# TensorE's order of work in the expert stage: v rows of the group before, ahead of or behind the beats of a gap

## The chip, the cores and the metric

One core of a Trainium2 chip runs the whole program. The metric is the device time of one execution in microseconds (us). Before the change three runs took 2586.25, 2587.06 and 2589.85 us; the median is 2587.06 us.

## What is computed

Two streams of tokens, a context (`x_prompt`, 128 tokens) and a latent grid (`x_sample`, 256 tokens), pass through two trunk layers of width 1024 in f32. A layer is a norm with modulation, one input projection that feeds four mixers (short gated convolution, latent attention, retention, pooling), an output projection with a gated residual, and then a retrieval of experts (PEER), again with a gated residual. A last norm gives the outputs; the context's caches and retention states are returned too. The retrieval, cut to its core:

```python
top_s, sel = lax.top_k(cand, PEER_TOPK)             # 8 heads x 16 experts a token
eidx = jnp.take_along_axis(cidx, sel, axis=-1)
gates = jax.nn.softmax(top_s.astype(jnp.float32), axis=-1)
...
a = jnp.einsum('td,thkd->thk', xb, u_tab[eb])       # one dot a pick with its u row
coef = gb.astype(xb.dtype) * jax.nn.gelu(a)
return jnp.einsum('thk,thkd->td', coef, v_tab[eb])  # weighted sum of the v rows
```

Every token has 128 picks, and for each a u row and a v row of 1024 f32 numbers (4 KB) are gathered from tables in HBM.

## The kernel before, in words

**Tiles and groups.** The tokens stand in six tiles of 128, tile 0 to 5: the context in layer 0, the grid's two in layer 0, then the same three in layer 1. For each tile the expert stage goes through 128 picks in 32 groups of four (`G`, `NG`). One pick is one indirect DMA for u and one for v, each of 128 rows of 4 KB (0.5 MB). There are six slots for u rows and six for v rows (`U_SLOTS`, `V_SLOTS`).

**One group.** VectorE (L2077 to L2087) makes four dots of the tile's hidden states with u rows (L2081), then adds those v rows of group i-1 that are its own (L2074), and multiplies gates and activations into `coef` (L2086). ScalarE (L1556 to L1570) makes the gelu between dots and `coef` (L1559), and then, for each row that is TensorE's, a diagonal matrix of the coefficients (L1570). TensorE (L1180 to L1192) adds the other v rows into two PSUM banks: a row is a product of its diagonal with the v row, 128x512 twice, which the profile shows as four matmuls (L1190). It does the rows of group i-1 at its entry for group i. GpSimd (L2163 to L2171) issues the gathers in a fixed order, the u row of pick n and the v row of pick n-4; a u fetch waits for the dot that frees its slot, a v fetch for the added row that frees its slot (L2143 to L2151).

**Gaps and beats.** All the other work is cut into beats (`beats`, L101), one entry per step of a stage such as `in` (input projection), `mla`, `ret`, `pool` (mixers), `out` (output projection), `ln`, `q` and `score` (queries and scores for the experts), `topk`, `modrow` and `modcol` (modulation of layer 1), `gatey` and `finish`. `along` (L384) deals them to the gaps ahead of the groups of a tile: gap i stands ahead of group i, and gaps 1 to 29 can hold beats. A planner's loads (`loads`, L161) set how many beats a gap gets, and from them `shares` (L205) says how many of a group's four v rows VectorE adds; the rest are TensorE's. A gap full of TensorE beats has three rows on VectorE and one on TensorE, a gap of top-k beats none and four.

**One order for all engines.** `schedule` writes one list, ORDER, of beats and entries `("groups", t, i, i + 1)`. Every engine walks through it and takes its own part of each beat: TensorE at L1205, ScalarE at L1584, VectorE at L2099, SyncE (the weight loads) at L823. Since each engine's queue is in order, TensorE in the kernel before does the beats of gap i, then the rows of group i-1, then the beats of gap i+1. Semaphores pass data on: a beat's PSUM bank is filled (`bank_filled`) and freed (`bank_free`); a row waits for `v_landed` and `diag_built` (L1186, L1188) and gives `v_free`. Weights come in blocks of up to 2 MB into two slots; a load waits until the last beat of the block two before it has filled its bank (L803).

The waits of one row on TensorE, and the walk that the change touches:

```python
pe.wait_ge(v_landed[pick % V_SLOTS], 16 * (pick // V_SLOTS + 1))
pe.wait_ge(diag_built, n)
...
for stage, i, *more in ORDER:
    if stage == "groups":
        groups(i, *more)
        continue
```

Of the kernel before, what the change touches and what calls it, by code (L numbers as in the profile page):

```python
# [48 lines left out]
NG = PICKS // G  # L49
# [160 lines left out]
def weight_blocks(stage):  # L210

    kind, *a = stage
    if kind == "modrow":
        yield ("w_mod", a[0], [(512 * a[1], 512)], ("modrow", *a))
    elif kind == "in":
        m = a[0]
        last = PROJ[m][-1]
        yield ("w_in", LAYER[m], [(OFF_MLA, LAT)], ("zm", last))
        yield ("w_in", LAYER[m], [(0, 512)], ("wide", m, "conv", last))
        yield ("w_in", LAYER[m], [(512, GROUP_W), (OFF_POOL, GROUP_W)], ("wide", m, "mixed", last))  # L220
        yield ("w_in", LAYER[m], [(OFF_RET, 512)], ("wide", m, "qk", last))
        yield ("w_in", LAYER[m], [(OFF_RET + 512, 512)], ("rvg", last))
    elif kind == "out":
        for b in range(2):
            yield ("w_out", LAYER[a[0]], [(512 * b, 512)], ("mix", TILES[a[0]][-1], b))
    elif kind == "q":
        for b in range(2):
            yield ("peer_w_q", LAYER[a[0]], [(512 * b, 512)], ("qp", a[0], 4 * b + 3))
# [251 lines left out]
def plan():  # L480

    ring, taken = 6, 2
    order = schedule()
    bank, place, blocks, value, total = {}, {}, [], {}, {}
    uses, at, size = [0] * ring, 0, ring
    for what, i, *_ in order:
        if what == "groups":
            if size == ring:
                size, at = ring - taken, 0
            continue  # L490
        for key in beats(what)[i][1]:
            bank[key] = (at, uses[at])
            place[key] = len(place)
            uses[at] += 1
            at = (at + 1) % size
        if i == 0:
            blocks += list(weight_blocks(what))
            for name, key in announced(what):
                total[name] = total.get(name, 0) + 1
                value[name, key] = total[name]  # L500

    blocks.sort(key=lambda b: place[b[3]])
    return ring, taken, uses, order, bank, blocks, value


def hybrid_step(nc, a, c, outs):

    y_prompt, y_sample, new_ckv, new_krope, new_state = outs
    RING, TAKEN, USES, ORDER, BANK, BLOCKS, VALUE = plan()
    WSLOTS = 2  # L510
    block_at = {}
# [4 lines left out]
    for n, (_, _, cols, _) in enumerate(BLOCKS):  # L516
        per_slot[n % WSLOTS] += 16 * len(cols)
        landed_at.append(per_slot[n % WSLOTS])

    with ExitStack() as ctx:  # L520
# [200 lines left out]
        def beat_of(i, stage, running, body, *args):  # L721

            if i == 0:
                running[stage] = body(*args)
            if running[stage] is None:
                assert len(beats(stage)) == 1, stage
            else:
                assert next(running[stage], "over") is None, stage
                if i == len(beats(stage)) - 1:
                    assert next(running[stage], "over") == "over", stage  # L730
# [63 lines left out]
        def _(sp):  # L794
# [28 lines left out]
            for stage, i, *_ in ORDER:  # L823
                if stage == "groups" or i:
                    continue
                if stage == ("keys", 1):

                    sp.wait_ge(picked_ready, nth("picked", (2, 1)))
                    sp.wait_ge(mixed_ready, nth("mixed", TILES[1][-1]))
                    layer_constants(1)  # L830
                if stage == ("finish", 3):

                    sp.wait_ge(y_conv_ready, nth("y_conv", 3))
                    sp.dma_start(normf, a["norm_f"].partition_broadcast(P)).then_inc(normf_landed, 16)
                for what, layer, _, last in weight_blocks(stage):
                    while n <= block_at[what, layer, last]:
                        weight(n)
                        n += 1
# [3 lines left out]
        def _(pe):  # L842
# [335 lines left out]
            def groups(t, lo, hi):  # L1178

                def group(i, first, last):  # L1180
                    rows = [r for r in range(G) if not on_vector(PICKS * t + G * i + r)]
                    for r in rows:
                        pick = PICKS * t + G * i + r
                        n = tensor_rows(pick)

                        pe.wait_ge(v_landed[pick % V_SLOTS], 16 * (pick // V_SLOTS + 1))  # L1186

                        pe.wait_ge(diag_built, n)  # L1188
                        for b in range(2):
                            mm = pe.matmul(ysum[:, b, :], diag[:, (n - 1) % DIAGS, :], vbuf[:, pick % V_SLOTS, 512 * b:512 * b + 512],  # L1190
                                           start=first and r == rows[0], stop=last and r == rows[-1], skip_group_check=True)
                        mm.then_inc(v_free, 1)  # L1192

                if lo <= 1 < hi:
                    if t:

                        pe.wait_ge(y_taken, nth("y_taken", t - 1))
                    group(0, True, False)
                for i in range(max(lo - 1, 1), hi - 1):
                    group(i, False, False)  # L1200
                if hi == NG:
                    group(NG - 1, False, True)

            running = {}
            for stage, i, *more in ORDER:  # L1205
                if stage == "groups":
                    groups(i, *more)
                    continue
                kind, *n = stage
                if kind == "start":  # L1210
                    beat_of(i, stage, running, start, *n)
                elif kind == "modrow":
                    beat_of(i, stage, running, modrow, *n)
                elif kind == "modcol":
                    beat_of(i, stage, running, modcol, *n)
                elif kind == "keys":
                    beat_of(i, stage, running, keys, *n)
                elif kind == "ln":
                    beat_of(i, stage, running, ln, *n)
                elif kind == "in":  # L1220
                    beat_of(i, stage, running, project, *n)
                elif kind == "mla":
                    beat_of(i, stage, running, mla, *n)
                elif kind == "ret":
                    beat_of(i, stage, running, ret, *n)
                elif kind == "pool":
                    beat_of(i, stage, running, pool_, *n)
                elif kind == "out":
                    beat_of(i, stage, running, out, *n)
                elif kind == "q":  # L1230
                    beat_of(i, stage, running, query, *n)
                elif kind == "score":
                    beat_of(i, stage, running, score, *n)
                elif kind == "gatey":
                    beat_of(i, stage, running, gatey, *n)
# [3 lines left out]
        def _(act):  # L1239
# [7 lines left out]
            def start(_):  # L1247
                act.wait_ge(bank_filled[slot("vec")], use("vec"))
                act.activation(cols[:, :], psum[slot("vec")][:, 0:VC + 96], ACT.Copy)\
                   .then_inc(bank_free[slot("vec")], 1)  # L1250
                act.wait_ge(bank_free[slot("vec")], use("vec") + 1)
                act.wait_ge(cond_padded, 1)
                act.activation(cond[:, 0:2 * DC].rearrange("p (k s) -> p s k", s=2), cols[:, 0:16].rearrange("p (s k) -> p s k", s=2), ACT.Silu)\
                   .then_inc(cond_ready, 1)
                act.wait_ge(cond_ready, nth("cond", 0))
# [985 lines left out]
```

## Time and profile before

| | us |
|---|---|
| median of three runs | 2587.06 |
| lowest, highest | 2586.25, 2589.85 |
| the profiled execution's own time | 2589.36 |
| its span (first to last instruction) | 2587.6 |
| TensorE matmul busy | 1896.0 (73%) |
| VectorE busy | 1691.5 (65%) |
| GpSimd busy | 1518.4 (59%) |
| ScalarE busy | 550.9 (21%) |
| bytes moved by DMA | 939.90 MB, 363 GB/s in the mean |

All times within the profile count from the span's start. The six expert stages begin at about 218 us and last to the end. Busy shares are means over stages with different limits, so the prediction reads them by stage. PE is TensorE, DVE is VectorE, ACT is ScalarE, POOL is GpSimd, L1190 is line 1190 of the kernel. In the order of time an instruction has its start, its duration, and in brackets how long its engine had been idle and what ended that.

### The profile page before, as it was taken

What the parts mean: (1) busy time and instruction counts of PE and PEld (TensorE: products, weight loads), DVE (VectorE), ACT (ScalarE), POOL (GpSimd) and SP (SyncE); (2) the same over time, 40 slices, a digit from 0 to 9 for tenths busy, and PEclk for the clock granted to TensorE, in tenths of its full rate; (3) what the DMA queues carried; (4) which work ended last, traced back from release to release, by engine and by line L of the source; (5) the groups of instructions that cost most, each with busy time, mean ns of one, the idle gap of its engine ahead of it and who ended that gap; (6) DMA issues with size and microseconds to landing.
All of it is one profiled execution on the core that took longest, in us unless ns stands there. A gap on an engine that the chain in (4) does not pass through costs nothing.

```text
span 2587.6 us, 19654 instructions
## 1 busy us (share of the span) xinstructions
PE 1896.0 (73%) x5402; PEld 858.3 (33%) x5402; DVE 1691.5 (65%) x3756; ACT 550.9 (21%) x1378; POOL 1518.4 (59%) x1562
## 2 busy tenths in 40 slices
PE   5778985786777555697767677677777777777776
PEld 2354443353232212243342233334422322222222
DVE  0327875777799655566779666677868887554454
ACT  1332223221121101212222122222211121111111
POOL 2004554656677534656656655556667777677774
PEclk8988987898999866897889988788989999999999
DMA  8756996999999999999999999789999999999998
GB/s 291 259 193 248 405 354 238 385 364 399 385 403 409 403 396 371 356 355 405 337 404 383 361 375 383 288 291 385 358 375 409 409 409 409 371 411 409 409 409 323
DMA packets 295971, 939.90 MB, mean 363 GB/s; under 512 B 30692, under 2 KB 44360, under 8 KB 295864
## 3 DMA queue, kind: packets, MB, share of 16 engines
q0 software_dynamic: 222496, 809.28, 80.7%
q1 hardware_dynamic: 71304, 127.38, 13.6%
q10 hardware_dynamic: 2064, 2.00, 0.2%
q8 instruction: 45, 0.74, 0.1%
q14 instruction: 62, 0.51, 0.1%
HBM read 936.55 MB, written 2.00 MB: 363 GB/s over the span
## 4 chain that ended last, share of the span: by engine, by line
DMA 28%; DVE 25%; PE 24%; POOL 10%; issue 7%; ACT 5%; SPq 1%; DVEq 0%; ACTq 0%; POOLq 0%
DMA vbuf<-in_peer_v_dram,eidx 12%; DVE ubuf L2081 11%; DMA ubuf<-in_peer_u_dram,eidx 9%; PE ysum L1190 8%; PE bank L922 5%; POOL vbuf L2138 5%; POOL ubuf L2138 5%; DMA wring<-in_w_mod_dram 4%; DMA wring<-in_w_in_dram 3%; DVE acc L2074 3%; PE bank L1156 2%; PE bank L1141 2%; SPq L819 1%; PE bank L865 1%; DVE scratch L1955 1%
## 5 line engine op out<-in xcount | busy, mean ns | idle before, releaser
L1190 PE MATMUL ysum<-vbuf,diag 128*128 128x512 f32 x2356 | 1205.7, 647 | 356.4 <-DMA vbuf<-in_peer_v_dram,eidx 238.5
L2081 DVE CUSTOM_DVE_ANT_0 ubuf<-ubuf,h_bank 128x1024 f32<-128x1024 f32 x768 | 910.2, 1219 | 383.1 <-DMA ubuf<-in_peer_u_dram,eidx 356.2
L2138 POOL DMA_INDIRECT ubuf<-in_peer_u_dram,eidx x768 | 741.5, 966 | 620.0 <-DVE dot L2081 255.7
L2138 POOL DMA_INDIRECT vbuf<-in_peer_v_dram,eidx x768 | 763.5, 994 | 399.0 <-issue 184.9
L1190 PEld LDWEIGHTS ysum<-vbuf,diag 128*128 128x128 f32 x2356 | 440.7, 202 | 1074.9 <-DMA vbuf<-in_peer_v_dram,eidx 560.3
L1559 ACT ACTIVATE act_dot<-dot 128x4 f32<-128x4 f32 x192 | 39.4, 205 | 1252.9 <-DVE dot L2081 1251.4
L2074 DVE SCALAR_TENSOR_TENSOR acc<-vbuf,coef,acc 128x1024 f32<-128x1024 f32 x173 | 221.9, 1283 | 66.0 <-DMA vbuf<-in_peer_v_dram,eidx 55.2
L1570 ACT ACTIVATE diag<-ident,coef 128x128 f32<-128x128 f32 x589 | 201.0, 393 | 251.2 <-DVE coef L2086 201.4
L922 PE MATMUL bank<-wring,hT 128*128 128x512 f32 (+1 forms) x432 | 200.3, 621 | 30.4 <-DMA wring<-in_w_in_dram 24.0
L922 PEld LDWEIGHTS bank<-wring,hT 128*128 128x128 f32 x432 | 87.6, 205 | 137.9 <-issue 102.8
L865 PE MATMUL bank<-wring,cond 128*32 128x512 f32 x320 | 57.5, 854 | 62.5 <-DMA wring<-in_w_mod_dram 56.6
L1156 PE MATMUL bank<-hT,wring 128*128 128x256 f32 (+1 forms) x464 | 84.5, 345 | 12.1 <-ACTq L1319 12.1
L1141 PE MATMUL bank<-wring,hT 128*128 128x512 f32 x192 | 85.1, 597 | 0.0
L1156 PEld LDWEIGHTS bank<-hT,wring 128*128 128x128 f32 x464 | 76.0, 201 | 22.3 <-ACTq L1319 12.7
L1953 DVE MAX8 scratch<-scratch 128x8 f32<-128x128 f32 (+1 forms) x144 | 36.6, 323 | 47.4 <-ACTq L1535 46.6
L2086 DVE TENSOR_TENSOR coef<-act_dot,gates 128x4 f32<-128x4 f32 x192 | 30.9, 161 | 55.6 <-ACT act_dot L1559 55.6
L2081 DVE DVE_READ_ACCUMULATOR2_ANT dot<- 128x1 f32 x768 | 63.1, 82 | 0.0
L1668 DVE TENSOR_TENSOR modc<-bank,cols 128x8 f32<-128x8 f32 x22 | 3.7, 167 | 88.3 <-PE bank L876 88.2
L900 PE MATMUL bank<-ident,xn 128*128 128x128 f32 x84 | 15.2, 334 | 54.1 <-DVE xn L1720 46.8
L1141 PEld LDWEIGHTS bank<-wring,hT 128*128 128x128 f32 x192 | 36.9, 192 | 46.5 <-issue 46.5
L1559 ACT ACT_TABLE_LOAD x35 | 44.9, 1283 | 5.8 <-DVE xn L2057 3.8
L1955 DVE FIND_INDEX8 scratch<-scratch 128x8 uint32<-128x128 f32 (+1 forms) x144 | 44.5, 329 | 0.0
(267 smaller groups left out, 1285.3 us busy)
## 6 DMA issues: line engine op xcount, KB each, us to landing
wring<-in_w_mod_dram SPq DMA_DIRECT2D x24, 2048.0 KB, 18.6
wring<-in_w_in_dram SPq DMA_DIRECT2D x12, 2048.0 KB, 19.9
wring<-in_w_out_dram SPq DMA_DIRECT2D x8, 2048.0 KB, 19.3
wring<-in_peer_w_q_dram SPq DMA_DIRECT2D x8, 2048.0 KB, 18.7
ubuf<-in_peer_u_dram,eidx POOLq DMA_INDIRECT x768, 9.0
vbuf<-in_peer_v_dram,eidx POOLq DMA_INDIRECT x768, 9.1
wring<-in_w_in_dram SPq DMA_DIRECT2D x8, 1024.0 KB, 13.4
wring<-in_w_in_dram SPq DMA_DIRECT2D x4, 1664.0 KB, 11.4
```

Source lines behind the costliest of these rows:

```text
L865: mm = pe.matmul(ps[g:g + 32, :], cond[:, 2 * k:2 * k + 32], w[:, k, :], start=(k < 4), stop=(k >= 4))
L922: mm = pe.matmul(ps[:, 0:n], hT[:, k, span([t])], w[:, k, 0:n], start=(k == 0), stop=(k == DC - 1))
L1141: mm = pe.matmul(ps[:, :], yT[:, k, cc], w[:, k, :], start=(k == 0), stop=(k == DC - 1))
L1156: mm = pe.matmul(ps[:, 0:T], w[:, k, P * i:P * i + P], hT[:, k, span(TILES[m])], start=(k == 0), stop=(k == DC - 1))
L1190: mm = pe.matmul(ysum[:, b, :], diag[:, (n - 1) % DIAGS, :], vbuf[:, pick % V_SLOTS, 512 * b:512 * b + 512], start=first and r == rows[0], ...
L1559: act.activation(act_dot[:, :], dot[:, :], ACT.Gelu_apprx_tanh).then_inc(gelu_done, 1)
L1570: act.activation(diag[:, (n - 1) % DIAGS, :], ident[:, :], ACT.Copy, scale=coef[:, i % 2, r:r + 1]).then_inc(diag_built, 1)
L1953: each(lambda k: dve.max(vals[k][:, 0:8], src[k]))
L1955: each(lambda k: dve.max_index(idx[k][:, 0:8], vals[k][:, 0:8], src[k]))
L2074: dve.scalar_tensor_tensor(out=acc[:, :], in0=vbuf[:, n % V_SLOTS, :], scalar=coef[:, i % 2, r:r + 1], in1=acc[:, :], op0=ALU.mult, op1=AL ...
L2081: dve.tensor_tensor_reduce(ubuf[:, n % U_SLOTS, :], ubuf[:, n % U_SLOTS, :], h2_bank[:, :, :].rearrange("p b n -> p (b n)"), 1.0, 0.0, ALU ...
L2138: pool.indirect_dma_start(buf[:, n % slots, :], None, rows, bass.IndirectOffsetOnAxis(eidx[:, t % 2, p:p + 1], 0))\
```

## The change

TensorE alone walks through another order, made from ORDER by a new function. For entries with `lo` over 1 the entry stands ahead of the beats that were dealt to its gap; gap 1 of each tile and everything outside the gaps stay as they were. So TensorE does the rows of group i-1, then the beats of gap i. The other engines, the assignment of PSUM banks and the split of v rows keep the old order.

```diff
+def tensor_order(order):
+
+    got, beside, within = [], [], False
+    for entry in order:
+        if entry[0] != "groups":
+            (beside if within else got).append(entry)
+            continue
+        _, t, lo, hi = entry
+        if lo > 1:
+            got += [entry] + beside
+        else:
+            got += beside + [entry]
+        beside, within = [], hi < NG
+    return got + beside
...
             running = {}
-            for stage, i, *more in ORDER:
+            for stage, i, *more in tensor_order(ORDER):
                 if stage == "groups":
                     groups(i, *more)
                     continue
```

## Rows read from the trace of the kernel before

**Rows 1.** Busy time by stage: stretch, its length, busy by engine, PEclk, DMA share, GB/s.

```profile
360.00:456.00 96.00, 63.16 (x256) 35.17 (x256) 61.82 (x112) 32.03 (x74) 46.36 (x48) 0.80 0.74 266
456.00:556.00 100.00, 78.23 (x273) 48.76 (x272) 69.49 (x101) 19.94 (x48) 62.99 (x60) 0.90 0.95 365
1640.00:1720.00 80.00, 51.69 (x204) 29.02 (x205) 50.57 (x91) 26.48 (x60) 34.59 (x36) 0.76 0.70 248
```

**Rows 2.** Order of time, VectorE, tile 5: `coef` of two groups in a row.

```profile
2303.26 0.16 DVE L2086 TENSOR_TENSOR coef<-act_dot,gates 128x4 f32<-128x4 f32 x1 [0.27 <-ACT act_dot L1559]
...
2313.50 0.16 DVE L2086 TENSOR_TENSOR coef<-act_dot,gates 128x4 f32<-128x4 f32 x1 [0.27 <-ACT act_dot L1559]
```

**Rows 3.** Order of time, TensorE, output projections of tile 0 (gaps 18 and 19).

```profile
462.30 1.88 PE L1190 MATMUL ysum<-vbuf,diag 128*128 128x512 f32 x4
464.02 7.03 PE L1141 MATMUL bank<-wring,hT 128*128 128x512 f32 x16
473.34 2.83 PE L1190 MATMUL ysum<-vbuf,diag 128*128 128x512 f32 x4 [2.29 <-ACT diag L1570]
475.96 7.89 PE L1141 MATMUL bank<-wring,hT 128*128 128x512 f32 x16
```

**Rows 4.** The same stretch on VectorE: `coef` (L2086) and products (L1935).

```profile
456.59 0.15 DVE L2086 TENSOR_TENSOR coef<-act_dot,gates 128x4 f32<-128x4 f32 x1
...
462.60 0.69 DVE L1935 TENSOR_TENSOR pT<-bank,scratch 128x512 f32<-128x512 f32 x1 [5.86 <-PE bank L1141]
...
472.60 0.15 DVE L2086 TENSOR_TENSOR coef<-act_dot,gates 128x4 f32<-128x4 f32 x1
...
483.99 0.69 DVE L1935 TENSOR_TENSOR pT<-bank,scratch 128x512 f32<-128x512 f32 x1 [1.05 <-PE bank L1141]
...
495.32 0.15 DVE L2086 TENSOR_TENSOR coef<-act_dot,gates 128x4 f32<-128x4 f32 x1
```

**Rows 5.** VectorE: `coef` at the ends of the output gaps, tiles 0, 2 and 3.

```profile
507.96 0.15 DVE L2086 TENSOR_TENSOR coef<-act_dot,gates 128x4 f32<-128x4 f32 x1
...
1279.59 0.15 DVE L2086 TENSOR_TENSOR coef<-act_dot,gates 128x4 f32<-128x4 f32 x1
...
1305.33 0.16 DVE L2086 TENSOR_TENSOR coef<-act_dot,gates 128x4 f32<-128x4 f32 x1
...
1719.81 0.16 DVE L2086 TENSOR_TENSOR coef<-act_dot,gates 128x4 f32<-128x4 f32 x1 [1.29 <-ACT act_dot L1559]
...
1773.41 0.16 DVE L2086 TENSOR_TENSOR coef<-act_dot,gates 128x4 f32<-128x4 f32 x1
```

**Rows 6.** Gap 9 of tile 3: the query projection on TensorE, its copy on VectorE.

```profile
1602.18 1.45 PE L968 MATMUL bank<-w_uq,scratch 128*128 128x384 f32 x4
...
1605.99 0.56 DVE L1783 COPY scratch<-bank 128x384 f32<-128x384 f32 x1
```

**Rows 7.** Queries of tile 3: gaps 22 and 23 on TensorE, `coef` of group 22.

```profile
1786.74 10.52 PE L1156 MATMUL bank<-hT,wring 128*128 128x256 f32 x48
...
1798.82 10.52 PE L1156 MATMUL bank<-hT,wring 128*128 128x256 f32 x48
...
1799.42 0.15 DVE L2086 TENSOR_TENSOR coef<-act_dot,gates 128x4 f32<-128x4 f32 x1
```

**Rows 8.** TensorE, tile 0: the last v row of group 23, behind gap 24's scores.

```profile
566.72 1.98 PE L1190 MATMUL ysum<-vbuf,diag 128*128 128x512 f32 x4 [2.10 <-DMA vbuf<-in_peer_v_dram,eidx]
```

**Rows 9.** Tile 3: `coef` of group 13, and TensorE's first beat of gap 14 (pooling).

```profile
1673.23 0.22 DVE L2086 TENSOR_TENSOR coef<-act_dot,gates 128x4 f32<-128x4 f32 x1 [0.27 <-ACT act_dot L1559]
...
1678.07 0.43 PE L1096 MATMUL bank<-band,zp 128*64 128x128 f32 x2
```

**Rows 10.** Who waited for whom, whole span: us in total, times, longest.

```profile
POOL vbuf L2138 <- PE ysum L1190: 180.0, 160, 13.0
...
PE ysum L1190 <- ACT diag L1570: 83.4, 24, 8.1
```

**Rows 11.** TensorE, tile 2: input projection right after a wait for weights.

```profile
1134.32 9.88 PE L922 MATMUL bank<-wring,hT 128*128 128x512 f32 x16 [6.08 <-DMA wring<-in_w_in_dram]
```

## The prediction, made from the above alone

> **What bounds the kernel now.** I read the busy time by stage first, then the order of time on single engines, then the sums of waits. No single engine is full. In the stretch with the output projections of tile 0 (456 to 556 us) the DMA engines are busy for 95% of the time, at 365 GB/s; in two stretches of mixer beats only for 74% and 70%, with TensorE and VectorE busy for about two thirds: there they wait for each other [rows 1]. Where no beats are dealt, one group follows the other at 10.24 us (two starts of the `coef` multiply, 2303.26 and 2313.50), so that each of a group's eight rows (four u, four v) takes 1.28 us of DMA time [rows 2]. The expert stage runs at the pace of the gathers, and the beats in the gaps are meant to vanish inside it. They can because TensorE works ahead: in the order of before it does the beats of gap i without waiting for group i-1. The output projection of gap 18 of tile 0 ran at 464.02, 8.6 us before the `coef` of group 17 started at 472.60, and VectorE took up its result right behind [rows 3, 4].
>
> **What the change moves.** It removes, adds and reprices no instruction; it moves TensorE's v rows of group i-1 from behind the beats of gap i to ahead of them, for every gap from 2 on. A row waits for its v row to land and for its diagonal, and the diagonal for `coef` of group i-1. So a wait is added: everything TensorE does in gap i now queues behind `coef` of group i-1. Behind it wait ScalarE's evictions of that gap (and, behind those, the gelu of group i), and VectorE's beats of that gap (and, behind those, the dots of group i). What ran side by side becomes one chain: coef, diagonal, rows, gap, eviction or product, dots, coef. The queues that the rows move past: POOL's fetches wait for freed v slots and get them sooner; SP's weight loads wait for the last beat of an older block and so start later.
>
> 86 gaps hold TensorE beats that are moved. Each class is priced by one gap.
>
> *Output projections, 10 gaps (17 to 20 of tile 0, 16 and 17 of tile 2, 17 to 20 of tile 3).* From the start of `coef` to the first matmul of a ready row 0.74 us (472.60 to 473.34); the row 1.72 (462.30 to 464.02); the projection 7.03; 0.1 to VectorE; then product, addition, four dots, three added rows up to `coef`: 10.00 (462.60 to 472.60) [rows 3, 4]. Sum 19.6 us, for seven such gaps. Three have a second row on TensorE (3.4 instead of 1.7) and a norm in the VectorE part (11.33, from 483.99 to 495.32): 22.7 [rows 4]. All ten now take 51.37 + 25.74 + 53.60 = 130.7 us, `coef` to `coef` [rows 4, 5]; new 7 x 19.6 + 3 x 22.7 = 205.3. Cost **+75**. This is the surest term, since the product stands first in VectorE's part of the gap.
>
> *Mixer gaps up to the scores, 17 gaps (7 to 12 of tile 0, 10 to 13 of tile 2, 6 to 12 of tile 3).* In gap 9 of tile 3 the query projection ran at 1602.18, and VectorE copied it at 1605.99, its first instruction after `coef` of group 8 [rows 6]. With three rows first the copy comes 0.74 + 3 x 1.72 + 1.45, or 7.4 us later. Twelve gaps have two to four rows; I take 5.8, since in some of them TensorE's part waits for ScalarE anyway. Five have one row, of which the same sum leaves 3.9; with the work that ran ahead of `coef`, 4.5. Cost 12 x 5.8 + 5 x 4.5 = **+92**, with bounds of 17 x 2.5 (a row and its lead alone) and 17 x 7.4.
>
> *Queries and second norms, 9 gaps.* TensorE is dense here, 12.08 us from one gap's beats to the next's (1786.74 to 1798.82). New: 0.74 + 1.72 + 10.52 and what lies between the last matmul and `coef`, 2.16 (1797.26 to 1799.42): 15.1, or 3.1 more [rows 7]. Some of these gaps wait for gathers now; I take 2.7. Cost **+24**, bounds 0 and 30.
>
> *Scores, 3 gaps (24 of tile 0, 8 of tile 1, 10 of tile 4).* In the first the scores now come ahead of the rows of group 23, all four of which stand on TensorE, the last not before 566.72 for want of its v row [rows 8]; VectorE's top-k waits for the scores. With rows that land sooner four of them take 0.74 + 4 x 1.72 = 7.6, and scores and eviction some 2.5 more: 10. The second has three rows, 6; the third feeds only ScalarE, 2. Cost **+18**, bounds 8 and 26.
>
> *Mixers from the softmax on, 10 gaps.* Here it helps. In tile 3 the beats of gap 14 began at 1678.07, behind four rows; with those done in the idle time ahead of gap 13's beats, they need only `coef` (1673.23), diagonal and one row: 1675.7, or 2.4 sooner [rows 9]. Two such places: gain **-5**, bounds -10 and 0.
>
> *The other 37 (input projection, modulation, late norms, gates).* Input projection and modulation feed ScalarE and have a bound of their own in the weight blocks; gates feed nothing soon. Together **+10**, bounds -10 and +45 (a row's 1.7 us on some 26 of them).
>
> *Clock.* A row of four matmuls took 2.83 us instead of 1.88, and the projection behind it 7.89 instead of 7.03, after TensorE had been idle for 2.29 us [rows 3]: 1.8 us a gap. TensorE will now idle for some 10 us in each output gap and several in each query gap, so I add 19 x 1.8 = **+34**. In the mixers part of this is in the durations already; their stages have a mean granted clock of 0.76 to 0.80 [rows 1].
>
> *Given back.* Four times a stretch without TensorE beats follows. The long periods let the slots fill, so that it starts with rows in hand: 4 x 4 rows x 1.28 = **-20**, bounds -40 and 0.
>
> Sum: 75 + 92 + 24 + 18 - 5 + 10 + 34 - 20 = +228. On the profiled execution (2589.36 us round a span of 2587.6) that gives 2817; the median of the runs shown lies 2.3 below it, so **2815**.
>
> **What speaks against it.** POOL waited 180 us for rows on TensorE to free v slots [rows 10]. The change frees them sooner, in the input projections by some 10 us a gap. But there the DMA engines have work queued already, so the fetches would only queue.
>
> **A rule against the sum.** What the rows show is that a wait costs speed afterwards: 16 matmuls of the input projection took 9.88 us right after a wait of 6.08 us for weights [rows 11], against 7.03 for as many of the output projection [rows 3]. The Trainium skill (TensorE: Matmul & The Clock Gate, section "What's actually happening") says that the array's clock is gated to 1.2 GHz when idle and released to 2.4 GHz by activity. By that rule every gap behind a fresh wait would pay what the input projection paid, which is the third rival below.
>
> **The rivals.**
> 1. *Freed slots win, it gets faster.* The place is the mixer stages, the ones with idle DMA: 26% of 96 us and 30% of 80 us, together 49 us [rows 1]. If the sooner frees fill all of it and nothing else moves, 2538. For it: POOL's 180 us. Against: it decides only if gap beats come on average less than 0.6 us later (49 over 86 gaps), and the output gaps alone come 7 later.
> 2. *The slots absorb much of it.* Six u and six v slots hold 12 x 1.28 = 15 us of gathers; if each of some 12 runs of slow gaps gives back 11, or 132 instead of the 20 that I count, it is 2703. Against: within a run of slow gaps the chain sets each period, not the gathers, so that full slots give back once, at its end.
> 3. *The clock falls in all 39 gaps of the output, mixer, query and score classes.* 39 x 2.85 = 111 us instead of 34: 2892.
> 4. *Nothing to see*, since the gathers cover it: 2587. Against: VectorE's product waits for the projection in its own queue.
>
> **How the numbers follow.** Chances: forecast 0.69, first rival 0.04, second 0.12, third 0.12, fourth 0.03. Lower bounds all at once would leave about +50, upper ones about +370; neither is likely. The range, 2690 to 2905, takes in the points of the second and third rivals and leaves out their far sides, the first and the fourth. Faster by over 0.2% (about what a measurement of this kernel tells from no change) is the first rival with a little for luck in the sizes, 0.05; within it 0.03; slower 0.92.
>
> **What would show it.** TensorE's wait for diagonals, 83.4 us in 24 waits now [rows 10], rises to some 300 us in 80 or more. The four periods of gaps 17 to 20 of tile 0 grow from 51.4 us to about 82, each with VectorE idle for some 9 us ahead of its product. The DMA share in the output projections falls from 0.95 to about 0.7. POOL's wait for TensorE's rows shrinks. The last tile stays at 10.24 a group. I am wrong if output gaps stay under 14 us, or if the DMA share of the mixer stages rises.

## The result, and the profile after

The changed kernel takes **2876.11 us** (median of four, 2874.89 to 2879.79) beside 2586.65 for the kernel before: 1.1116 times as long, 95% interval 1.1102 to 1.1131. It is slower by 289.5 us, where 228 were forecast; 2876 lies inside the range of 2690 to 2905. The profiled execution took 2875.45 us, its span 2873.7. Lines of the changed kernel stand 16 below those of before (L1190 is now L1206, L2086 is L2102).

The sums of waits of the changed kernel, whole span (us in total, times, longest), beside [rows 10]:

```profile
POOL ubuf L2154 <- DVE dot L2097: 644.9, 155, 23.9
PE ysum L1206 <- ACT diag L1586: 554.7, 103, 13.4
...
DVE pT L1951 <- PE bank L1157: 133.7, 12, 14.0
...
POOL vbuf L2154 <- PE ysum L1206: 45.9, 106, 2.0
```

TensorE's wait for diagonals rose from 83.4 us to 554.7, VectorE's for the output projections (L1951, L1935 before) from 39.5 us in 8 waits to 133.7 in 12. GpSimd's wait for rows that free v slots fell from 180.0 to 45.9, as the change would have it. But that engine issues u and v fetches in one queue, and it now waits for the dots of VectorE instead (255.7 us before, 644.9 now). Sooner v slots alone did not bring the fetches sooner.

TensorE and VectorE in order of time, output projections of tile 0 (gaps 17 to 19), beside [rows 3, 4]:

```profile
516.11 1.96 PE L1206 MATMUL ysum<-vbuf,diag 128*128 128x512 f32 x4 [1.73 <-ACT diag L1586]
517.90 7.03 PE L1157 MATMUL bank<-wring,hT 128*128 128x512 f32 x16
535.80 3.75 PE L1206 MATMUL ysum<-vbuf,diag 128*128 128x512 f32 x4 [10.87 <-ACT diag L1586]
539.35 7.86 PE L1157 MATMUL bank<-wring,hT 128*128 128x512 f32 x16
```

```profile
515.37 0.16 DVE L2102 TENSOR_TENSOR coef<-act_dot,gates 128x4 f32<-128x4 f32 x1 [1.21 <-ACT act_dot L1575]
525.07 0.69 DVE L1951 TENSOR_TENSOR pT<-bank,scratch 128x512 f32<-128x512 f32 x1 [9.54 <-PE bank L1157]
...
535.07 0.15 DVE L2102 TENSOR_TENSOR coef<-act_dot,gates 128x4 f32<-128x4 f32 x1
547.31 0.69 DVE L1951 TENSOR_TENSOR pT<-bank,scratch 128x512 f32<-128x512 f32 x1 [12.09 <-PE bank L1157]
...
557.31 0.15 DVE L2102 TENSOR_TENSOR coef<-act_dot,gates 128x4 f32<-128x4 f32 x1
...
602.76 0.15 DVE L2102 TENSOR_TENSOR coef<-act_dot,gates 128x4 f32<-128x4 f32 x1
```

This is the chain that was forecast: `coef` at 515.37, the row at 516.11 (0.74 later), the projection at 517.90, VectorE's product at 525.07, next `coef` at 535.07. While TensorE multiplies, VectorE is idle for 9.54 us, and while VectorE works, TensorE is idle for 10.87. The gap takes 19.7 us. In the kernel before, VectorE took up the product of gap 18 right behind `coef` (472.60), without a wait:

```profile
472.79 0.69 DVE L1935 TENSOR_TENSOR pT<-bank,scratch 128x512 f32<-128x512 f32 x1
```

In the next gap of the changed kernel a new cost stands on top: the row takes 3.75 instead of 1.96 us, the projection 7.86 instead of 7.03, and the gap 22.2.

A mixer gap, gap 9 of tile 3, beside [rows 6]:

```profile
1805.00 8.24 PE L1206 MATMUL ysum<-vbuf,diag 128*128 128x512 f32 x12 [9.80 <-ACT diag L1586]
1813.08 1.46 PE L984 MATMUL bank<-w_uq,scratch 128*128 128x384 f32 x4
```

```profile
1804.26 0.15 DVE L2102 TENSOR_TENSOR coef<-act_dot,gates 128x4 f32<-128x4 f32 x1
1814.64 0.56 DVE L1799 COPY scratch<-bank 128x384 f32<-128x384 f32 x1 [10.22 <-PE bank L984]
...
1825.27 0.15 DVE L2102 TENSOR_TENSOR coef<-act_dot,gates 128x4 f32<-128x4 f32 x1
```

The copy comes 10.4 us after `coef`, 7.4 had been worked out: three rows take 8.1 us where three times 1.72 were reckoned. In the kernel before, the same three rows took 5.42 us, with no idle time ahead of them:

```profile
1606.63 5.42 PE L1190 MATMUL ysum<-vbuf,diag 128*128 128x512 f32 x12
```

The stages as sums (stretch, its length, busy by engine, granted clock, DMA share, GB/s), the output projections of tile 0 first, then the mixers of tile 3 from gap 10 on, beside [rows 1]:

```profile
515.00:603.00 88.00, 43.67 (x92) 18.78 (x92) 40.59 (x61) 8.77 (x23) 35.25 (x34) 0.76 0.70 254
1830.00:1925.00 95.00, 52.70 (x192) 27.91 (x190) 50.38 (x93) 18.95 (x45) 37.44 (x37) 0.77 0.61 213
```

The output stage, bound by gathers before (DMA share 0.95), is now at 0.70: TensorE and VectorE are each busy for half of it, one after the other. Where no beats are dealt, nothing changed; tile 5, VectorE, beside [rows 2]:

```profile
2742.77 0.16 DVE L2102 TENSOR_TENSOR coef<-act_dot,gates 128x4 f32<-128x4 f32 x1 [0.27 <-ACT act_dot L1575]
2753.01 0.16 DVE L2102 TENSOR_TENSOR coef<-act_dot,gates 128x4 f32<-128x4 f32 x1 [0.27 <-ACT act_dot L1575]
```

**Class by class.** Each trace has 192 starts of `coef`, so every gap has a length, `coef` to `coef`. Summed over the classes of the forecast, as differences to the kernel before; the last three columns belong to experiments below:

| class (gaps) | before, us | forecast, with clock | after | TensorE's wait alone | clock kept up | behind the first beat |
|---|---|---|---|---|---|---|
| output projections (10) | 130.7 | 75 + 18 | +88.5 | +68.2 | +74.7 | +0.7 |
| mixers up to the scores (17) | 228.1 | 92 | +131.3 | +56.1 | +97.3 | +59.7 |
| queries, second norms (9) | 139.7 | 24 + 16 | +24.1 | +9.1 | +15.1 | -6.7 |
| scores (3) | 36.8 | 18 | +18.4 | +4.0 | +18.5 | +0.4 |
| mixers from the softmax on (10) | 155.5 | -5 | +0.8 | -1.1 | +1.7 | +5.7 |
| input projection, modulation, late norms, gates (37) | 523.3 | 10 | +38.6 | +0.7 | +43.9 | +14.2 |
| the rest (gaps without TensorE beats, tile starts, the time to the first `coef`) | | -20 | -15.6 | -3.4 | -9.9 | -4.6 |
| sum, at the last `coef` | | +228 | +286.1 | +133.6 | +241.3 | +69.5 |

Each column is one profiled execution. Where a class kept the order of before, its sum still moved by up to 5.5 us from kernel to kernel (the mixers), so that differences of a few us in one class mean little.

### The profile page after: what moved, and what is told of

It reads as the page before. It is cut to its first block and busy times, and to the rows that moved or that the text cites. A ratio compares the mean times of both kernels' runs of the same rounds, so it can differ in the third digit from the quotient of the medians.

```text
span 2873.7 us, 19654 instructions
## 1 busy us (share of the span) xinstructions
PE 1925.4 (67%) x5402; PEld 865.9 (30%) x5402; DVE 1688.7 (59%) x3756; ACT 553.6 (19%) x1378; POOL 1535.0 (53%) x1562
## 5 line engine op out<-in xcount | busy, mean ns | idle before, releaser
L1206 PE MATMUL ysum<-vbuf,diag 128*128 128x512 f32 x2356 | 1264.2, 675 | 791.2 <-ACT diag L1586 554.7
L2154 POOL DMA_INDIRECT ubuf<-in_peer_u_dram,eidx x768 | 743.9, 969 | 1001.2 <-DVE dot L2097 644.9
L2154 POOL DMA_INDIRECT vbuf<-in_peer_v_dram,eidx x768 | 777.7, 1013 | 286.9 <-issue 194.0
L1206 PEld LDWEIGHTS ysum<-vbuf,diag 128*128 128x128 f32 x2356 | 460.2, 211 | 1539.9 <-issue 1015.9
L938 PE MATMUL bank<-wring,hT 128*128 128x512 f32 (+1 forms) x432 | 194.1, 605 | 23.7 <-DMA wring<-in_w_in_dram 17.9
L2102 DVE TENSOR_TENSOR coef<-act_dot,gates 128x4 f32<-128x4 f32 x192 | 31.1, 162 | 162.0 <-ACT act_dot L1575 162.0
L1951 DVE TENSOR_TENSOR pT<-bank,scratch 128x512 f32<-128x512 f32 x12 | 8.3, 691 | 133.7 <-PE bank L1157 133.7
L881 PE MATMUL bank<-wring,cond 128*32 128x512 f32 x320 | 48.1, 728 | 21.5 <-DMA wring<-in_w_mod_dram 15.2
```

The costliest lines, as they stand in the source:

```text
L881: mm = pe.matmul(ps[g:g + 32, :], cond[:, 2 * k:2 * k + 32], w[:, k, :], start=(k < 4), stop=(k >= 4))
L938: mm = pe.matmul(ps[:, 0:n], hT[:, k, span([t])], w[:, k, 0:n], start=(k == 0), stop=(k == DC - 1))
L2102: dve.tensor_tensor(coef[:, i % 2, :], act_dot[:, :], gates[:, t % 2, G * i:G * i + G], ALU.mult).then_inc(coef_done, 1)
L2154: pool.indirect_dma_start(buf[:, n % slots, :], None, rows, bass.IndirectOffsetOnAxis(eidx[:, t % 2, p:p + 1], 0))\
```

## The experiments

The theory to be tested: TensorE's beats ran a gap ahead of `coef`, the change takes that head start away, and each gap becomes one chain. Its rivals: freed slots take much of it back; the clock is a large part or none; the loss is not where the forecast put it.

### One class of gaps at a time

Five kernels have the new order in one class alone:

```diff
+OUT_GAPS = {(0, i) for i in range(17, 21)} | {(2, 16), (2, 17)} | {(3, i) for i in range(17, 21)}
+MIX_GAPS = {(0, i) for i in range(7, 13)} | {(2, i) for i in range(10, 14)} | {(3, i) for i in range(6, 13)}
+SOFT_GAPS = {(0, i) for i in range(13, 17)} | {(2, 14), (2, 15)} | {(3, i) for i in range(13, 17)}
+IN_GAPS = {(0, i) for i in range(2, 7)} | {(2, i) for i in range(2, 10)} | {(3, i) for i in range(2, 6)}
+MOD_GAPS = {(0, 28), (0, 29)} | {(1, i) for i in range(19, 28)}
+AHEAD = OUT_GAPS
...
-        if lo > 1:
+        if (t, lo) in AHEAD:
```

**Output projections alone.**

> The rows stand ahead of the beats in the ten output-projection gaps alone, everywhere else behind them as before. Lost lookahead (each gap becomes one chain, and pays where it stands): the ten gaps together take about 219 us instead of 131, as in the changed kernel, so 2587 + 80 to 95 = 2667 to 2682. Absorbed by the slots (a slow run of gaps is paid back by what follows): less than half of that, under 2630. Freed v slots: no gain is possible here, since the DMA engines are 95% busy; nothing under 2587.

2677.46 us, ratio 1.0351 (1.0332 to 1.037). The ten gaps grew by 92.0 us, no other class by more than 1.5. The profiled execution was the fastest of the four (2669.6 us), and its mixers came out 5.5 us shorter.

**Mixers up to the scores alone** (`AHEAD = MIX_GAPS`).

> The rows stand ahead of the beats in the seventeen mixer gaps up to the scores alone. Lost lookahead: 359 us instead of 228 in these gaps, as in the changed kernel, so 2587 + 115 to 140 = 2702 to 2727. If the forecast's price for them (92 us) was right and the rest came from their neighbours' new order: 2665 to 2690. Freed v slots: these stages have idle DMA, so if sooner frees help anywhere it is here, and the time stays under 2650.

2722.56 us, ratio 1.0525 (1.0505 to 1.0544). The seventeen gaps grew by 133.9 us: the price after, not the 92 of the forecast.

**Input projection and modulation alone** (`AHEAD = IN_GAPS | MOD_GAPS`).

> The rows stand ahead of the beats in the 28 gaps of the input projection and of the modulation alone. Lost lookahead: TensorE is dense and its beats feed ScalarE, whose eviction stands ahead of the gelu, so a part is lost here too; by the changed kernel's gaps 32 us, 2587 + 15 to 40 = 2602 to 2627. Freed v slots: POOL waited for TensorE's rows above all here, so sooner frees win and the time falls, 2560 to 2585. The forecast (gathers and weights bound these stages): 2582 to 2600.

2611.97 us, ratio 1.0092 (1.0073 to 1.0111): the input projection's gaps grew by 22.8 us, the modulation's by 9.4, and gaps without TensorE beats gave back 6.4. Here the slots of v came free far sooner, as the waits of this kernel show (180.0 before):

```profile
POOL vbuf L2162 <- PE ysum L1214: 91.4, 132, 11.7
```

Half of that wait is gone, but the wait for dots grew from 255.7 us to 356.7, and the kernel is slower all the same. That speaks against the first two rivals where they had most to free.

**Mixers from the softmax on alone** (`AHEAD = SOFT_GAPS`).

> The rows stand ahead of the beats in the ten mixer gaps from the softmax on alone, where TensorE waits for VectorE anyway and rows are ready. The forecast: rows fill the wait, 2.4 us in two places, 2587 - 5 (2579 to 2586). Lost lookahead with nothing to gain: in the changed kernel these gaps took 156.3 us against 155.5, so 2587 + 0 to 4. Freed v slots: the sooner frees fill the idle DMA, 2540 to 2575.

2587.23 us, ratio 1.0000 (0.9986 to 1.0013). The gain of 5 us was not there. Gap 14 of tile 3 shows why; VectorE's line of before stands first, then this kernel in order of time:

```profile
1683.78 2.42 DVE L1798 TENSOR_REDUCE stat<-bank 128x1 f32<-128x384 f32 x4 [10.33 <-PE bank L1006]
```

```profile
1673.08 0.16 DVE L2110 TENSOR_TENSOR coef<-act_dot,gates 128x4 f32<-128x4 f32 x1 [0.27 <-ACT act_dot L1583]
1673.82 3.75 PE L1214 MATMUL ysum<-vbuf,diag 128*128 128x512 f32 x4 [4.88 <-ACT diag L1594]
1677.50 0.69 PE L1120 MATMUL bank<-band,zp 128*64 128x128 f32 x2
...
1683.62 2.42 DVE L1822 TENSOR_REDUCE stat<-bank 128x1 f32<-128x384 f32 x4 [10.38 <-PE bank L1030]
```

The four rows of group 12 are out of the way, as forecast. But the one row of group 13, behind a wait of 4.88 us, took 3.75 us and not 1.72, so that the pooling began 4.42 us after `coef`, beside 4.84 before, and its first matmuls took 0.69 us instead of 0.43. VectorE took up the scores 10.54 us after `coef`, beside 10.55 before. The slow clock took what the order had gained. In gap 14 of tile 0 the row took 3.75 us as well, and the gap became 0.6 us shorter.

**All the other gaps alone.** `AHEAD` is what none of the five sets holds: queries and norms, scores, late norms and gates, and gaps without TensorE beats.

> The rows go ahead in all gaps but those of the outputs, the mixers, the input projection and the modulation: queries and second norms, scores, late norms and gates, and gaps that hold no work of TensorE. If the gaps add up, this closes the sum: the whole change took 289.5, the four parts run so far 254.6 together, so 2612 to 2632. The forecast's price for these gaps was 24 + 18 and a share of 10, less 20 given back: 2609 to 2632 as well. If one part's loss had been covered by another's in the whole change: under 2600.

2634.57 us, ratio 1.0197 (1.0178 to 1.0216), 49.1 more and so a little over what was expected: queries and norms +27.4, scores +18.9, late norms and gates +6.2. Added up, the five ratios stand 11.65% above 1, the whole change 11.16%; at the last `coef` of the profiled executions the five make 277 us, the whole 286. So the classes add up, as well as these runs can tell.

### TensorE's wait alone

The order of before, and one wait more: ahead of the beats of gap i TensorE waits for the diagonals of group i-1, and adds the rows behind the beats as before.

```diff
 groups(i, *more)
+ready = tensor_rows(PICKS * i + G * more[1] - 1) if 1 <= more[0] < NG - 1 else None
...
+if ready is not None and beats(stage)[i][1]:
+    pe.wait_ge(diag_built, ready)
+    ready = None
```

> The order of the kernel before, with one wait added: TensorE waits for the diagonals of group i - 1 ahead of the beats of gap i, and still adds the rows behind them. The rows' own time (13 rows in the output gaps, 41 in the mixers', at 1.7 to 3.75 us) then stands behind the beats and not ahead of them, and only the head start over the diagonals is lost. If the lost head start is most of the price: 2740 to 2800. If the price is the rows' own time ahead of the beats, or what they free (the slots of v) too early: 2587 to 2620.

2724.76 us, ratio 1.0548 (1.0531 to 1.0564). TensorE in gap 18 of tile 0:

```profile
493.81 9.38 PE L1141 MATMUL bank<-wring,hT 128*128 128x512 f32 x16 [9.06 <-ACT diag L1575]
503.03 1.88 PE L1190 MATMUL ysum<-vbuf,diag 128*128 128x512 f32 x4
```

The lost head start makes the output gaps 68.2 us longer of the 88.5, with the rows still behind the projection; a slow projection (9.38 us, not 7.03) is in that. But the run stands below the 2740 to 2800 that were expected if the head start is most of the price: it is 139 of 290 us, a little under half. In the mixers it is 56.1 of 131.3. There one gap has up to four rows, 41 in all seventeen, and these ahead of the beats are a price of their own. In the 37 gaps of the input projection, modulation, late norms and gates the wait alone cost next to nothing (0.7 of 38.6).

### The rows behind the first beat

The rows of group i-1 go behind the first TensorE beat of gap i, so TensorE keeps a head start of one beat.

```diff
+first = next((k + 1 for k, (stage, i) in enumerate(beside) if beats(stage)[i][1]), 0)
-            got += [entry] + beside
+            got += beside[:first] + [entry] + beside[first:]
```

> The rows stand behind the first TensorE beat of each gap, ahead of the others: TensorE may run ahead by one beat. Lost lookahead: the output gaps hold one TensorE beat that matters and so lose nothing (131 us as before); mixer gaps hold two or three and lose a part, as do queries and input projections, which stay dense; 2587 + 20 to 90 = 2607 to 2677. If it is not how far TensorE runs ahead but where the rows stand relative to the frees of v slots: near the changed kernel's 2876 or, where sooner frees help, under 2587.

2655.72 us, ratio 1.0255 (1.022 to 1.0291). An output gap holds one projection, so there this is nearly the order of before, and the ten gaps took 131.4 us, 0.7 more. Mixer gaps, with several beats, lost 59.7: one beat ahead is not enough for them. Queries and second norms got **shorter**, by 6.7; the last run comes from this.

### The clock

In these two kernels the changed order stays, and TensorE gets matmuls to do while it waits for diagonals; the next product in the same bank overwrites them. First nine in each output gap and four in each mixer gap:

```diff
+def stay_busy(key, n):
+    pe.wait_ge(bank_free[slot(*key)], use(*key))
+    for _ in range(n):
+        pe.matmul(psum[slot(*key)][:, :], ident[:, :], band[:, 0, :, :].rearrange("p f n -> p (f n)"), start=True, stop=True)
...
+if (i, more[0]) in BUSY:
+    stay_busy(next(key for what, k in walk[at + 1:] for key in beats(what)[k][1]), BUSY[i, more[0]])
```

> The changed kernel, with added matmuls whose result is overwritten (identity times a constant, 128x512): ahead of the rows, nine of them in each output gap and four in each mixer gap, into the bank that the gap's first beat will fill. They fill idle time of TensorE and add no wait that the kernel before did not have at that place. If the fall of TensorE's clock is part of the loss (a row took 3.75 us instead of 1.72 and the projection 7.86 instead of 7.03 in gap 18 of tile 0): some 2.9 us back in each of the 10 output gaps and 2.3 in each of the 17 mixer gaps, 2876 - 50 to 70 = 2806 to 2826, and a row behind them takes under 2 us. If the loss is the chain of waits alone: 2870 to 2880, or above it where an added matmul is in the way.

2893.2 us (2876.59 to 2896.92), ratio 1.1183 (1.1146 to 1.122): no gain on the whole. The profiled execution is the fastest of the five; in it the mixers came out 10.7 us shorter than in the changed kernel, and the outputs 16.0 longer. Gap 18 of tile 0 on TensorE (L1231 are the added matmuls):

```profile
532.77 7.89 PE L1231 MATMUL bank<-band,ident 128*128 128x512 f32 x18
543.80 3.75 PE L1214 MATMUL ysum<-vbuf,diag 128*128 128x512 f32 x4 [3.14 <-ACT diag L1602]
```

The added matmuls ended 3.14 us before the row could start, and the row was as slow as without them. The granted clock was 1.00 (2.4 GHz) while they ran, and 0.50 (1.2 GHz) under the row. In the three output gaps with a wait of under 2 us they stood in the way instead: these grew from 19.7 us to 25.5. That left the question open, so in the next kernel their number was fitted to the wait of each of 28 output, mixer and query gaps.

> The changed kernel, with TensorE given added matmuls (whose output is overwritten by the product that follows in the same bank) to fill its wait for the diagonals, their number fitted to the wait of each of 28 gaps as the profile of the changed kernel shows it (12 in gap 18 of tile 0, none where the wait was under 2.5 us), ahead of the rows. If the low clock is part of the price: the rows take under 2 us again and the projection 7.03, the seven output gaps that idled come out 2.7 us shorter each, the sixteen mixer gaps 2 us, some of the five after the outputs too: 2800 to 2826. If the price is the lost lookahead and the order alone: 2870 to 2880.

2828.14 us (2824.34 to 2830.64), ratio 1.0938 (1.0921 to 1.0955), 48 us below the changed kernel and 2 above the end of what was expected with the clock in the price. The same gap, the mixer gap shown above, and the output stage of tile 0:

```profile
533.37 1.96 PE L1212 MATMUL ysum<-vbuf,diag 128*128 128x512 f32 x4 [0.57 <-ACT diag L1600]
535.16 7.03 PE L1163 MATMUL bank<-wring,hT 128*128 128x512 f32 x16
...
1782.68 5.31 PE L1212 MATMUL ysum<-vbuf,diag 128*128 128x512 f32 x12
1787.83 1.45 PE L990 MATMUL bank<-w_uq,scratch 128*128 128x384 f32 x4
```

```profile
515.00:595.00 80.00, 77.76 (x186) 34.02 (x184) 40.66 (x60) 8.39 (x20) 31.81 (x31) 1.00 0.71 256
```

The granted clock is 1.00, or 2.4 GHz, all through the stage, the row takes 1.96 us and the three rows of the mixer gap 5.31 instead of 8.24. The order of work is that of the changed kernel. So the low clock is 56.7 us of the price in these gaps: 13.7 in the output gaps, 34.0 in the mixers, 9.0 in the queries (last but one column of the table against "after"). Not all of it reached the end: the other gaps came out 12 us longer together than in the changed kernel, so that the kernel gained 48 us, and 45 at the last `coef`. What is left of the price is the chain and the rows ahead of the beats.

### A version that beats both

Five gaps in which the rows behind the first beat had done well; all others as before.

```diff
+MID = {(0, 21), (0, 22), (0, 23), (2, 18), (3, 6)}
...
+if (t, lo) in MID:
+    got += beside[:first] + [entry] + beside[first:]
+else:
+    got += beside + [entry]
```

> The order of the kernel before, except in five gaps (21 to 23 of tile 0, 18 of tile 2, 6 of tile 3), where the rows go behind the first beat of TensorE in the gap instead of behind all. In the run with the rows behind the first beat everywhere these five were 13.4 us shorter together, and the gaps after two of them 2.7 longer. If that is theirs and not due to what went before: 2573 to 2580. If it was due to the shift of the gaps before: 2585 to 2590.

2576.4 us (six runs, 2573.89 to 2582.08), ratio **0.9966** (0.9954 to 0.9978): faster than the kernel before by 0.34%, a small gain whose interval lies below 1. At the last `coef` the profiled execution, the slowest of the six, is 7.3 us ahead of the kernel before, and gaps 21 to 23 of tile 0 make 7.1 of that (47.1 us to 40.0; gap 23 alone from 17.3 to 12.1). The other two gaps gained nothing here: gap 18 of tile 2 took 17.5 us beside 17.0, gap 6 of tile 3 23.2 beside 19.6, and that gap varied from 14.9 to 24.9 in kernels that left its order alone. The waits of GpSimd and VectorE in gaps 21 to 23 of tile 0 show why these three gained; first the kernel before (508 to 556 us), then this one (508 to 549):

```profile
POOL vbuf L2138 <- PE ysum L1190: 15.4, 3, 10.6
DVE ubuf L2081 <- DMA ubuf<-in_peer_u_dram,eidx: 11.7, 5, 3.8
```

```profile
POOL vbuf L2158 <- DVE acc L2094: 4.8, 3, 2.0
DVE ubuf L2101 <- DMA ubuf<-in_peer_u_dram,eidx: 4.3, 3, 2.3
```

Before, the rows stood behind two or three query beats of 3.5 us each. GpSimd waited 15.4 us for the v slots that they free, and the u fetches behind it in its queue came late too: VectorE waited 11.7 us for u rows. Behind the first beat the rows free the slots sooner, the wait for u rows falls to 4.3 us, and the next beats still run ahead of `coef`. Busy time over the three gaps, before and then here:

```profile
508.00:555.00 47.00, 39.28 (x180) 31.82 (x180) 28.07 (x41) 10.67 (x25) 23.94 (x25) 0.89 0.91 347
```

```profile
508.00:548.00 40.00, 36.90 (x159) 29.57 (x160) 28.16 (x42) 10.66 (x25) 27.10 (x25) 0.91 1.03 405
```

The DMA engines, at 0.91 before, are full (1.03).

## Why the prediction was right, and where it was short

**The mechanism** was right: a wait for `coef` ahead of the beats, and the rows behind that wait. The lost head start alone costs 139 us (2724.76 beside 2585.5), with a slow clock behind its waits. The other 150 came only with the rows ahead of the beats. In the outputs that remainder is 20.3 us for 13 rows, in the mixers 75.2 for 41; at 1.72 us a row [rows 3] the rows' own time would be 22 and 71, an estimate. No run has the rows' time without the wait, and how much of the clock's price belongs to either is open. The forecast's signs hold: the wait for diagonals grew (554.7 us in 103 waits; some 300 in 80 or more were named), the four periods of gaps 17 to 20 of tile 0 went from 51.4 to 87.4 us (82 named) with VectorE idle for 9.5 to 13 us ahead of its products (9 named), the DMA share of that stage fell to 0.70 (0.7 named) and that of the mixers to 0.61, GpSimd's wait for rows shrank, the last tile kept its 10.24.

**Output projections, +75 and 18 of clock:** 74.7 with the clock kept up, and 13.7 more without. Every step of the chain came out as read: 19.6 forecast, 19.7 measured for a gap with one row where the clock was up. The rows of the kernel before held each of its terms, which is why this term was the surest.

**Mixers up to the scores, +92:** the step that failed is "in the mixers part of this is in the durations already", by which their clock was counted at nothing. With the clock kept up they cost 97.3, close to the 92; without, 131.3. Sixteen of the seventeen gaps idle for over 4 us ahead of their rows in the changed kernel, and pay 2.1 us each (34.0 over 16). The mean granted clock of 0.76 to 0.80 before [rows 1] was no reason: the three rows of the mixer gap shown took 5.42 us before, 8.24 behind their new wait, and 5.31 with the wait filled. A mean over a stage didn't tell how fast these rows ran.

**The third rival** took 2.85 us for each of 39 gaps, 111 in all. Filling the waits of 28 gaps gave 2.0 us back in each, or 56.7 in all: between the 34 of the forecast and this; the kernel as a whole gained 48 us. In the outputs and queries the forecast's 34 was too much (22.7), in the mixers its nothing too little. The Trainium skill (TensorE: Matmul & The Clock Gate, section "What's actually happening") has the clock released by activity and low without it. The runs agree: the row behind a filled wait took 1.96 us at a granted clock of 1.00 (2.4 GHz), the row behind an idle time of 10.87 us 3.75 at 0.50 (1.2 GHz).

**Queries and second norms, +24 and 16 of clock:** 24.1 in all, 15.1 and 9.0. Only five of the nine gaps idled for more than 2 us ahead of their rows. And the order of before did harm here that the forecast didn't see, the late v slots; in gap 23 of tile 0 the rows ahead even gained (17.3 to 13.8 us).

**Scores, +18:** 18.4, with some luck: the three gaps cost 7.7, 7.7 and 3.1 us where 10, 6 and 2 were reckoned, and the errors cancel.

**Input projection, modulation, late norms and gates, +10:** 38.6, near the upper bound of 45, the row's time on some 26 gaps. "Feed ScalarE and have a bound of their own" hid less than was counted. It wasn't the head start: the wait alone cost these gaps 0.7 us. How much of the rest is the rows' own time and how much the clock was not tried apart.

**Softmax on, -5, and given back, -20:** +0.8 and -15.6. The 2.4 us at gap 14 left the clock out once more: the sum had the one row at 1.72 us, and behind the wait it took 3.75. Of the 15.6, 4.9 fell before the first `coef` and so were not given back by any stretch; gaps without TensorE beats gave 10.4.

**Slots.** The first two rivals fell for the reason that the forecast gave: within a run of slow gaps the chain sets the period, and GpSimd's wait moved from TensorE's rows to VectorE's dots. But their mechanism exists. In gaps 21 to 23 of tile 0, with a part of the head start kept, earlier frees were worth 7 us.

Added up: the mixers' clock (34) and their rows (5), the 37 other gaps (29), the softmax gaps (6) and the rest (4) are missing, 78; the queries and the outputs were counted 20 too high (16 + 4). That is the 58 between +228 and the +286 at the last `coef`.

**The bounds.** With the outputs and the clock, which have none, held at their values, the bounds of the other terms leave +100 and +336 all at once, not the "about +50" and "about +370" of the prediction. The range itself was drawn round the rivals, not from these two sums.

## What to carry to other kernels

Where an engine takes its work in order, as TensorE did here, work that waits for another engine's newest result goes behind work that doesn't. An independent beat put behind such a wait turns two parallel engines into one chain, and the rows put ahead of it add their own time; both prices can be read gap by gap from the kernel before. A new wait of TensorE also cost speed afterwards, some 2 us on average in the 28 gaps where it was filled, and a low mean clock in the old profile didn't say that this was paid already. Sooner frees helped only where transfers set the pace (three gaps here), and there the place behind the first independent beat served both.

## What was not expected of the hardware

Keeping TensorE busy made the whole kernel faster in one of two tries only. Nine added matmuls (18 in the profile, over 7.89 us) that ended 3.14 us ahead of the waiting row gave a row of 3.75 us; where they ended 0.57 us ahead, it was 1.96. A row 1.73 us after other work took 1.96 as well (at 516.11 in the changed kernel). What runs first behind the wait pays: with the rows first, the row took 1.8 us more and the projection 0.83 more (3.75 and 7.86); with the projection first, it took 9.38 instead of 7.03 and the row behind it was back at 1.88. And the added matmuls didn't slow VectorE's own instructions: it was busy for 40.66 us in the filled output stage and 40.59 in the unfilled.
